# Seventy-two dummy products between the last expert columns of an eight-core decoder layer

## The chip, the cores and the metric

The kernel runs as one launch on the 8 cores of one Trainium2 chip, which form two dies of four. Each core has TensorE (matrix products, PE in the rows), VectorE (DVE), ScalarE (ACT), GpSimd (POOL), and SyncE (SP), which issues most of the transfers; 16 DMA engines per core move data between memory (HBM) and the on-chip memory (SBUF). Products land in PSUM, which has eight banks. The metric is device microseconds of the slowest core.

## The reference

One layer of a decoder over 256 tokens of width 1024: a mixing sub-layer with two groups of heads, a cross-attention on 256 memory tokens, and a channel mixer that looks experts up (PEER). What the change touches is the last of the three, cut to its core:

```python
q = (xc @ w_q).reshape(T, 8, 2, 128)                       # 8 heads, two half queries
sc = einsum('thpc,hpnc->thpn', q, sub_keys)                # 128 keys for each half
top_s, top_i = top_k(sc, 16)                               # then 16 of the 16 x 16 sums
experts, g = ..., softmax(best_s)                          # 16 experts for each token and head
ue, ve = u[experts], v[experts]                            # rows of 1024 floats each
act = gelu(einsum('td,thkd->thk', xc, ue))
y = einsum('thk,thkd->td', g * act, ve)
```

## The kernel before

Each core owns 32 tokens and computes everything for them. The projections and the attentions take the first 135 us or so; TensorE is fed there from a ring of weights that SyncE loads.

**The experts.** 32 tokens by 8 heads by 16 experts make 4096 rows of `u` and of `v`. With 4 heads of 32 tokens on the 128 partitions they form 32 columns (`COLS`): 2 halves of the heads by 16 experts. For each column j GpSimd issues one indirect DMA (line 431) that gathers for every partition the row of `u` and that of `v` side by side, 1 MB, into one of 12 slots (`gathered`, a view of the tile `room`). The last four columns, 28 to 31, are gathered in two halves (line 438): first the four `u` halves, then the four `v` halves. A gather waits until an earlier one has landed, so that about four are under way, and for j of 12 and more until column j - 12 has been used (`v_used`).

**VectorE** multiplies each `u` row with the token's vector and sums it (`dot_group`, line 1417). ScalarE applies gelu to a group of columns (line 1027), and VectorE multiplies by the gates and spreads the weights into a 128 x 32 matrix for each column (`weigh_group`, line 1427, tile `spread`, which lies in `k_memt`), which raises `spread_ready` once for a group. Groups (`SPANS`) have four columns up to column 27, and then two: 28 with 29, and 30 with 31.

**TensorE** runs the loop at line 767 over the columns in order. For column j it waits for `spread_ready` of its group and for the landing of the `v` rows, and issues four products (line 773): `spread` of the column is stationary, and a quarter of the `v` rows, 128 x 256, moves. All columns accumulate in bank 5 of PSUM. The last product of a column raises `v_used`. When all 32 columns are in, VectorE adds the residual (line 1453), and four small transfers store the output. In float32 a product takes two pairs of a weight load and a matmul in the records, so a column is 8 rows of the profile and a group of four columns 32.

**`keep_warm(n, b)`** (line 571) issues n products of the identity with itself, 128 x 128, into bank b, that nobody reads. The kernel calls it four times already: 6 at its start, 9 after the rows of x are turned, 3 and 2 around the output projection of the cross-attention: 20 products, 40 rows of the profile.

TensorE takes its instructions in program order; nothing but that order and the two waits decides when a column's products start.

Of the kernel before, what the change touches and what calls it, by code (L numbers as in the profile page):

```python
# [85 lines left out]
COLS = 2 * TOPK  # L86
# [39 lines left out]
def hybrid_layer(nc, x, mem, weights, keys, ffn_gain_row, cols, consts, uv_rows, out):  # L126
    with ExitStack() as ctx:
# [204 lines left out]
        def landed(engine, table, j):  # L332

            if table == "v" and j >= COLS - HALVED:
                engine.wait_ge(v_half_done[j - (COLS - HALVED)], 16)
            else:
                engine.wait_ge(gather_done[j % GSLOTS], 16 * (j // GSLOTS + 1))
# [106 lines left out]
        def _(pe):  # L444
# [321 lines left out]
            peer_scores(1)  # L766


            for j in range(COLS):
                pe.wait_ge(spread_ready, SPAN_OF[j] + 1)  # L770
                landed(pe, "v", j)
                for q in range(QUADS):
                    ins = pe.matmul(ps[q * OWN:(q + 1) * OWN, 5, 0:FQ], spread[:, j, :],  # L773
                                    gathered[j % GSLOTS][:, D + q * FQ:][:, 0:FQ], start=(j == 0), stop=(j == COLS - 1))
                ins.then_inc(v_used, 1)

        @block.scalar
        def _(act):
# [742 lines left out]
```

## Time and profile before

| | us |
|---|---|
| median of 3 runs | 235.78 |
| the three runs | 233.64, 235.78, 239.68 |
| the profiled execution | 235.16 |
| span of its slowest core (core 6) | 232.8 |
| spans of the eight cores | 229.9 to 232.8 |
| busy on core 6: TensorE / VectorE / ScalarE / GpSimd | 142.0 / 128.5 / 66.7 / 45.5 |

The span runs from the first to the last instruction of a core; the profiled execution's time is 2.4 us longer than the longest span. Each row of a timeline is a run of like instructions: its start, its length, the engine, the line, the operation, how many, and in brackets the idle time ahead of it and what ended it. A row of the windows gives, for one stretch, the busy time of each engine with its count, then the clock that TensorE was granted (1.00 is 2.4 GHz, 0.50 is 1.2 GHz; in between, a stretch had both), the busy share of the DMA engines, and what they moved in GB/s.

### The profile page before, as it was taken

The numbers are of one execution on the slowest core, as the hardware profiler recorded it, in microseconds if no ns is written. First come the engines' busy times: TensorE is split into PE (matmuls) and PEld (weight loads), VectorE is DVE, ScalarE is ACT, GpSimd is POOL, SyncE is SP. The second block draws the span as 40 slices with busy tenths as digits, with TensorE's granted clock in tenths as the row PEclk, the third lists the DMA queues.
The fourth block names the chain that finished last, engine by engine and source line by source line (L and its number), as shares of the span: only waits on it lengthen the run. The fifth ranks groups of instructions, "written<-read, shape, count | busy, mean of one in ns | idle before, by whom it ended". The sixth has DMA issues, their size and how long they took to land.

```text
span 232.6 us, 3825 instructions; the slowest of 8 cores (229.9 to 232.8 us)
## 1 busy us (share of the span) xinstructions
PE 142.0 (61%) x1486; PEld 99.8 (43%) x1486; DVE 128.5 (55%) x431; ACT 66.7 (29%) x167; POOL 45.5 (20%) x52
## 2 busy tenths in 40 slices
PE   5999799988889995589885234104440506060633
PEld 4889689867666883378552012002110202020200
DVE  0299785478545527311248679989535444353740
ACT  2870498557555550301022362020000000000000
POOL 3100000000000000000006133223444334368500
PEclk9999999999999999558998755755775555557557
DMA  6999999999999999999998999999999999999980
GB/s 154 256 331 316 328 326 318 318 338 325 340 278 377 321 321 335 334 345 285 337 287 258 306 328 335 341 342 325 341 347 332 340 344 331 340 337 323 299 294 26
DMA packets 11473, 72.46 MB, mean 312 GB/s; under 512 B 1344, under 2 KB 1600, under 8 KB 3776
## 3 DMA queue, kind: packets, MB, share of 16 engines
q1 hardware_dynamic: 6176, 38.61, 51.7%
q0 software_dynamic: 5184, 33.56, 43.2%
q8 instruction: 11, 0.18, 0.3%
q10 hardware_dynamic: 96, 0.07, 0.1%
q14 instruction: 6, 0.05, 0.1%
HBM read 72.10 MB, written 0.13 MB: 310 GB/s over the span
## 4 chain that ended last, share of the span: by engine, by line
DMA 40%; DVE 23%; PE 20%; ACT 7%; issue 5%; POOL 1%; POOLq 1%; SPq 1%; DVEq 0%; ACTq 0%
DMA room<-uv_rows,expert_i 20%; DMA room<-weights 16%; DMA room<-uv_rows,halved_i 5%; DVE room L1417 4%; PE ps L466 4%; PE ps L699 3%; DVE junk L1363 3%; PE ps L544 2%; PE ps L514 2%; PE ps L773 2%; ACT w_hi L840 2%; POOL room L438 1%; PE ps L551 1%; DVE ring_lo L1080 1%; PE ps L479 1%
## 5 line engine op out<-in xcount | busy, mean ns | idle before, releaser
L773 PE MATMUL ps<-room,k_memt 128*32 128x256 f32 x256 | 29.6, 631 | 63.7 <-DVE k_memt L1427 59.3
L1417 DVE SCALAR_TENSOR_TENSOR room<-room,mem_rows 128x1024 f32<-128x1024 f32 x32 | 38.7, 1225 | 29.5 <-DMA room<-uv_rows,expert_i 28.0
L773 PEld LDWEIGHTS ps<-room,k_memt 128*32 128x32 f32 x256 | 10.6, 165 | 82.3 <-DVE k_memt L1427 64.9
L431 POOL DMA_INDIRECT room<-uv_rows,expert_i x28 | 32.1, 1146 | 51.4 <-DMA room<-uv_rows,expert_i 40.2
L1027 ACT ACTIVATE acts<-dots 128x4 f32<-128x4 f32 (+1 forms) x9 | 1.8, 205 | 70.6 <-DVE room L1417 70.6
L341 POOL TENSOR_TENSOR stage<-stage 128x4 f32<-128x4 f32 x1 | 0.2, 199 | 111.3 <-DVE stage L1346 111.3
L1080 DVE TENSOR_TENSOR ring_lo<-room,w_hi 128x2048 fp32r<-128x2048 f32 x6 | 13.7, 2289 | 10.9 <-ACT w_hi L840 10.9
L466 PE MATMUL ps<-stage,x_rows 128*128 128x256 f32 x64 | 14.8, 384 | 1.5 <-ACT room L819 1.5
L544 PE MATMUL ps<-room,turned 128*32 128x256 f32 x192 | 12.8, 415 | 3.1 <-DMA room<-weights 2.9
L466 PEld LDWEIGHTS ps<-stage,x_rows 128*128 128x128 f32 x64 | 11.9, 190 | 4.2 <-ACT room L819 2.3
L840 ACT ACTIVATE w_hi<-room 128x2048 fp32r<-128x2048 f32 x5 | 9.6, 1915 | 6.1 <-DMA room<-weights 6.1
L438 POOL DMA_INDIRECT room<-uv_rows,halved_i x8 | 10.3, 1282 | 3.9 <-PE ps L773 1.9
L544 PEld LDWEIGHTS ps<-room,turned 128*32 128x32 f32 x192 | 6.5, 116 | 7.8 <-issue 4.4
L1086 DVE SCALAR_TENSOR_TENSOR x_lo<-ps,gain,x_hi 128x128 fp32r<-128x128 f32 x16 | 4.4, 343 | 9.8 <-ACT x_hi L845 9.8
L819 ACT ACTIVATE room<-ps,gain 128x256 f32<-128x256 f32 x16 | 6.6, 469 | 4.6 <-PE ps L466 4.6
L574 PE MATMUL ps<-ident 128*128 128x128 f32 x40 | 6.8, 331 | 1.7 <-POOL ident L401 1.7
L526 PE MATMUL ps<-room,turned 128*32 128x128 f32 x192 | 6.9, 298 | 0.6 <-DVE turned L1282 0.6
L574 PEld LDWEIGHTS ps<-ident 128*128 128x128 f32 x40 | 6.4, 247 | 1.7 <-POOL ident L401 1.7
L699 PE MATMUL ps<-mprobs_t,mem_rows 128*128 128x128 f32 x32 | 6.4, 393 | 0.7 <-DVE mprobs_t L1305 0.7
L699 PEld LDWEIGHTS ps<-mprobs_t,mem_rows 128*128 128x128 f32 x32 | 6.3, 304 | 1.1 <-DVE mprobs_t L1305 1.1
L551 PE MATMUL ps<-ident,parts_sb 128*128 128x128 f32 x9 | 2.8, 353 | 5.9 <-ACT parts_sb L864 4.8
L1363 DVE SCALAR_TENSOR_TENSOR junk<-const,stage 128x54 f32<-128x54 f32 (+1 forms) x31 | 6.2, 254 | 0.1
(211 smaller groups left out, 256.4 us busy)
## 6 DMA issues: line engine op xcount, KB each, us to landing
room<-weights SPq DMA_DIRECT2D x31, 1024.0 KB, 17.3
x_rows<-x SPq DMA_DIRECT2D x2, 512.0 KB, 5.9
room<-weights SPq DMA_DIRECT2D x2, 512.0 KB, 9.6
mem_rows<-mem SPq DMA_DIRECT2D x1, 1024.0 KB, 26.2
stage<-keys SPq DMA_DIRECT2D x1, 1024.0 KB, 14.2
const<-consts SPq DMA_DIRECT2D x1, 619.0 KB, 27.0
normed<-x SPq DMA_DIRECT2D x4, 128.0 KB, 9.7
gain_row<-ffn_gain_row SPq DMA_DIRECT2D x1, 512.0 KB, 12.9
```

Source lines behind the costliest of these rows:

```text
L431: pool.indirect_dma_start(out=place, out_offset=None, in_=uv_rows, in_offset=bass.IndirectOffsetOnAxis(ap=expert_i[:, j // TOPK, j % TOPK: ...
L438: pool.indirect_dma_start(out=place[:, w * D:(w + 1) * D], out_offset=None, in_=halves, in_offset=bass.IndirectOffsetOnAxis(ap=halved_i[:, ...
L466: ins = pe.matmul(ps[:, b, k % 2 * SEQ:][:, 0:SEQ], x_rows[:, s, k * P:(k + 1) * P], weighed[s], start=(s == 0), stop=(s == 1))
L526: ins = pe.matmul(ps[c * OWN:(c + 1) * OWN, b, 0:P], turned[:, 4 * a + k, :], raw_of(n)[:, k, c * P:(c + 1) * P], start=(first and k == 0) ...
L544: ins = pe.matmul(ps[c * OWN:(c + 1) * OWN, b, 0:2 * P].rearrange("p (u n) -> p u n", u=2), turned[:, 4 * a + k, :], both[:, :, k, c * P:( ...
L574: pe.matmul(ps[:, b, 0:P], ident[:], ident[:], start=True, stop=True)
L699: ins = pe.matmul(ps[:, 6 + k // 4, (k % 4) * P:][:, 0:P], mem_rows[:, s, k * P:(k + 1) * P], mprobs_t[:, s, :], start=(s == 0), stop=(s = ...
L773: ins = pe.matmul(ps[q * OWN:(q + 1) * OWN, 5, 0:FQ], spread[:, j, :], gathered[j % GSLOTS][:, D + q * FQ:][:, 0:FQ], start=(j == 0), stop ...
L840: act.activation(hi_of(n), raw_of(n), ACT.Copy).then_inc(w_hi_ready, 1)
L1080: dve.tensor_tensor(lo_of(n), raw_of(n), hi_of(n).bitcast(F32), ALU.subtract).then_inc(w_lo_ready, 1)
L1363: step.on(dve.scalar_tensor_tensor(match[:, k, 0:n], iota_cand[:, 0:n], best_at[:, half, k:k + 1], cand_id[:, half, 0:n], ALU.is_equal, AL ...
L1417: dve.scalar_tensor_tensor(row, row, 1.0, x_rep, ALU.mult, ALU.mult, accum_out=dots[:, j:j + 1]).then_inc(dots_done, 1)
```

## The change

A table gives for five columns a number of dummies, and the loop over the columns issues them into bank 7 behind the column's last product: 36 behind column 23, 16 behind 27, 10 behind 28, 6 behind 29 and 4 behind 30. Everything else is as it was.

```diff
+            AT_END = {COLS - 9: 36, COLS - 5: 16, COLS - 4: 10, COLS - 3: 6, COLS - 2: 4}
             for j in range(COLS):
                 pe.wait_ge(spread_ready, SPAN_OF[j] + 1)
                 landed(pe, "v", j)
                 for q in range(QUADS):
                     ins = pe.matmul(ps[q * OWN:(q + 1) * OWN, 5, 0:FQ], spread[:, j, :],
                                     gathered[j % GSLOTS][:, D + q * FQ:][:, 0:FQ], start=(j == 0), stop=(j == COLS - 1))
                 ins.then_inc(v_used, 1)
+                keep_warm(AT_END.get(j, 0), 7)
```

On TensorE, at the end of the program, the order of the matmuls changes as follows. Line 773 is the column product before and line 774 the same after, four for a column, and line 574 is the dummy; what stands here counts each product once.

```order
 L744 MATMUL ps<-stage 32x128 x8
-L773 MATMUL ps<-room,k_memt 32x256 x128
+L774 MATMUL ps<-room,k_memt 32x256 x96
+L574 MATMUL ps<-ident 128x128 x36
+L774 MATMUL ps<-room,k_memt 32x256 x16
+L574 MATMUL ps<-ident 128x128 x16
+L774 MATMUL ps<-room,k_memt 32x256 x4
+L574 MATMUL ps<-ident 128x128 x10
+L774 MATMUL ps<-room,k_memt 32x256 x4
+L574 MATMUL ps<-ident 128x128 x6
+L774 MATMUL ps<-room,k_memt 32x256 x4
+L574 MATMUL ps<-ident 128x128 x4
+L774 MATMUL ps<-room,k_memt 32x256 x4
```

The row of 128 products is cut in six: 24 columns, 4 columns, and then four single ones, with dummies between the pieces. No instruction of another engine moves.

## Rows read from the trace of the kernel before

**Rows 1.** The page, part 2: busy tenths in 40 slices of 5.8 us

```profile
PE   5999799988889995589885234104440506060633
PEclk9999999999999999558998755755775555557557
```

**Rows 2.** Chain that ended last, core 6, from 217 us: start, us, what

```profile
217.57 10.47 DMA room<-uv_rows,halved_i
228.04 0.14 issue
228.18 1.11 PE ps L773 x8
...
229.38 0.42 DVE mem_rows L1453
```

**Rows 3.** Timeline of TensorE, core 6, columns 20 to 31

```profile
204.65 3.64 PE L773 MATMUL ps<-room,k_memt 128*32 128x256 f32 x32 [9.51 <-DVE k_memt L1427]
217.28 3.64 PE L773 MATMUL ps<-room,k_memt 128*32 128x256 f32 x32 [8.99 <-DVE k_memt L1427]
224.41 1.08 PE L773 MATMUL ps<-room,k_memt 128*32 128x256 f32 x8 [3.50 <-DMA room<-uv_rows,halved_i]
225.70 2.31 PE L773 MATMUL ps<-room,k_memt 128*32 128x256 f32 x16 [0.20 <-DMA room<-uv_rows,halved_i]
228.18 1.08 PE L773 MATMUL ps<-room,k_memt 128*32 128x256 f32 x8 [0.17 <-DMA room<-uv_rows,halved_i]
```

**Rows 4.** Windows, core 6: us, PE, PEld, DVE, ACT, POOL busy, PEclk, DMA share, GB/s

```profile
204.65:208.29 3.64, 3.64 (x32) 1.38 (x32) 1.23 (x2) 0.00 (x0) 1.65 (x2) 0.50 0.99 320
208.30:211.70 3.40, 0.00 (x0) 0.00 (x0) 1.23 (x2) 0.00 (x0) 2.07 (x3) 0.98 1.01 342
211.70:217.20 5.50, 0.00 (x0) 0.00 (x0) 2.90 (x7) 0.21 (x1) 4.59 (x4) 0.51 0.96 324
217.28:220.92 3.64, 3.64 (x32) 1.38 (x32) 2.71 (x6) 0.20 (x1) 1.60 (x1) 0.50 0.95 282
220.92:224.41 3.49, 0.00 (x0) 0.03 (x1) 2.47 (x4) 0.11 (x1) 0.00 (x0) 0.50 0.95 344
224.41:229.26 4.85, 4.32 (x32) 0.90 (x32) 0.39 (x2) 0.10 (x1) 0.00 (x0) 0.50 0.26 105
```

**Rows 5.** Timeline of TensorE, core 6: dummies (L574) and products of 32-wide weights

```profile
1.71 2.93 PE L574 MATMUL ps<-ident 128*128 128x128 f32 x12 [1.71 <-POOL ident L401]
...
106.27 0.83 PE L574 MATMUL ps<-ident 128*128 128x128 f32 x6
107.04 1.93 PE L724 MATMUL ps<-room,own_mem 128*32 128x256 f32 x32
...
109.79 0.61 PE L574 MATMUL ps<-ident 128*128 128x128 f32 x4
```

**Rows 6.** One line, L574, core 6: durations ns min/median/max, first and last start

```profile
L574 PE MATMUL ps<-ident x40: 275/275/580, 1.7 to 110.1; 128*128 128x128 f32 x40
```

**Rows 7.** Windows, core 6, where the clock held and where it fell

```profile
110.56:120.40 9.84, 6.94 (x90) 4.17 (x90) 2.75 (x18) 1.51 (x6) 0.24 (x2) 1.00 0.99 343
122.50:127.10 4.60, 0.00 (x0) 0.00 (x0) 4.01 (x29) 1.43 (x7) 2.13 (x3) 0.94 0.85 217
127.20:130.45 3.25, 3.25 (x32) 1.55 (x32) 2.67 (x17) 0.48 (x1) 0.00 (x0) 0.58 1.00 303
```

**Rows 8.** Timeline of TensorE, core 7, columns 24 to 31

```profile
214.48 3.64 PE L773 MATMUL ps<-room,k_memt 128*32 128x256 f32 x32 [8.72 <-DVE k_memt L1427]
223.15 1.08 PE L773 MATMUL ps<-room,k_memt 128*32 128x256 f32 x8 [5.02 <-DVE k_memt L1427]
...
226.91 1.08 PE L773 MATMUL ps<-room,k_memt 128*32 128x256 f32 x8 [0.17 <-DMA room<-uv_rows,halved_i]
```

**Rows 9.** Spans and mean granted clock of two other cores

```profile
core 2: 232.6 us, clock 0.786
...
core 7: 231.5 us, clock 0.782
```

**Rows 10.** Windows 70 to 80 us, cores 6 and 7

```profile
70.00:80.00 10.00, 9.78 (x71) 7.32 (x70) 5.28 (x19) 6.23 (x18) 0.00 (x0) 1.00 1.01 332
70.00:80.00 10.00, 9.78 (x71) 7.31 (x70) 5.31 (x18) 6.07 (x18) 0.00 (x0) 1.00 1.00 337
```

**Rows 11.** Timeline of GpSimd, core 6: the last gather that it issues

```profile
217.57 1.60 POOL L438 DMA_INDIRECT room<-uv_rows,halved_i  x1 [0.30 <-issue]
```

**Rows 12.** Timeline of TensorE, core 6: waits for weights, 110 to 129 us

```profile
113.85 1.93 PE L544 MATMUL ps<-room,turned 128*32 128x256 f32 x32 [1.36 <-DMA room<-weights]
...
127.20 3.25 PE L544 MATMUL ps<-room,turned 128*32 128x256 f32 x32 [4.82 <-DMA room<-weights]
```

## The prediction

> **What bounds the kernel now.** I read the profile from its end backwards. The chain of waits of core 6, the slowest, closes with a transfer [rows 2]: the last half gather, issued at 217.57 us and landed at 228.04. Behind it stand only the eight rows of column 31 on TensorE (1.11 us), VectorE's last addition (0.42 us) and the stores; 232.8 less 229.26, when column 31 ends [rows 3], leaves 3.54 us that the change does not touch. Next the slices [rows 1]: from the middle of the span on, TensorE is busy for less than half of its time, in bursts, and the clock hovers between 5 and 8 tenths.
>
> The timeline gives the bursts [rows 3]. Columns 20 to 23 and 24 to 27 take 3.64 us each and wait 9 us for VectorE's `spread`; columns 28 to 31 come singly, 1.25 us apart (from 224.41, 225.70 and 228.18, with two in the row between), and each waits for its own half gather. The windows put the clock beside it [rows 4]: 0.50 in both bursts and in the tail. After the first burst it was 0.98 for 3.40 us, in which TensorE had nothing to do, and fell again. So TensorE does work at half clock here; but in the tail the landing of each gather releases it, and of a faster column only the last can shorten the end.
>
> **Prices.** A dummy at full clock: the six rows of three dummies take 0.83 us [rows 5] and a single row 0.275 us [rows 6], so (0.83 - 0.275)/5 = 0.111 us a row, 0.222 us a dummy. The four rows give (0.61 - 0.275)/3 = 0.112, the same. At half clock: (2.93 - 0.58)/11 = 0.214 us a row, 0.427 us a dummy. A column at half clock: (3.64 - 1.08)/24 = 0.107 us a row [rows 3], so 0.85 us, and 0.23 us until its last result is out. At full clock I take half of it, 0.43 us; 32 rows of the same shape on 32-wide weights took 1.93 us there [rows 5] against 3.64 us.
>
> **Behind column 23, 36 dummies.** On core 6 the burst's issue ends at 204.65 + 3.41 = 208.06. The clock rose there just then, so 36 x 0.222 = 8.0 us, until 216.05: before 217.28, when columns 24 to 27 are released. On a core where the burst does not raise the clock, the dummies begin at half. Bound: the burst of 3.64 us passed wholly at 0.50 [rows 4], another of 3.25 us had a mean of 0.58 [rows 7], so some 2.7 of it at half. With at most 3.6 us more at half, 1.8 us of work is lost: until 217.9, or 0.6 us late. Columns 24 to 27 then take 1.7 us instead of 3.4, which pays for that. Nobody waits for these columns: a gather into a slot waits for the column 12 before it, the last one for column 19, which was used before, and the last gather is issued at 217.57 [rows 11] by other waits. I cost this part at nothing. The gain of 1.7 us is worth nothing either, because column 28 starts at its gather's landing.
>
> **Behind column 27, 16 dummies.** 217.28 + 1.71 + 16 x 0.222 = 222.54 us, 1.9 us before column 28. Hidden too, on core 7 as well: 214.48 + 5.26 = 219.74 against 223.15 [rows 8].
>
> **Behind 28, 29 and 30: 10, 6 and 4 dummies.** Here lies the price. Columns are 1.25 us apart; at full clock a column leaves 0.82 us, room for 3 dummies. Ten take 2.2 us. From column 28 on TensorE then waits for nothing any more: 4 x 0.43 + 20 x 0.222 + 0.22 = 6.4 us, all at full clock. The tail took 229.26 - 224.41 = 4.85 us before [rows 3]. Hence **+1.5 us** on core 6. Column 31's own speed-up (0.4 us) is in that sum; the other columns' is lost in the queue behind the dummies.
>
> **The clock when the tail begins.** This is the term that the trace of before does not show. Between the sixteenth dummy and column 28 TensorE idles 1.9 us on core 6 and 3.4 us on core 7. A wait of 1.36 us [rows 12] did not lower the clock, which was 1.00 in the whole stretch around it [rows 7]. One of 4.82 us did: 0.94 in it and 0.58 in the burst behind. Low end: it holds everywhere, nothing to add. High end: it falls and the tail stays at half throughout, 4 x 0.85 + 20 x 0.427 + 0.23 = 12.2 us, +7.3 us. Between them: it falls at the tail's start and comes back as in the bursts above, after 2.7 to 3.6 us; that loses 1.35 to 1.8 us, so +2.9 to +3.3 us. On core 6 alone the gap is nearer to the one that held. But cores 2 and 6 end within 0.2 us of each other [rows 9], core 7 has the longest gap and ends only 1.3 us earlier, and the slowest of eight counts: one fall among them is enough. I take **+2.9 us**, a fall on the slowest core.
>
> The Trainium skill has a rule on this (TensorE: Matmul & The Clock Gate, section "HAM oscillation — how this bites in real kernels"): waits for transfers between bursts put TensorE back to the slow clock, and every burst then starts slow. By it the gaps above end in a fall and the sum is the +2.9; by the row with the 1.36 us wait it would be +1.5. The same page (Part 1, on the peak-current limiter) also speaks against more dense products on all cores: 13 of 16 clock pulses once three cores of a die run them. By that the tail would be an estimated 7.9 us instead of 6.4. Cores 6 and 7 held a granted 1.00 with TensorE busy for 9.78 of 10 us [rows 10], so I leave it out.
>
> **Sum.** 235.16 us of the profiled execution + 2.9 = 238.1 us. That execution lies 0.6 us below the median of the runs shown, 235.78; against it the forecast is +1.0%.
>
> **Rivals.**
> *The clock holds* through the gaps on all late cores. For it: the 1.36 us wait. Against it: gaps of up to 3.4 us, eight cores. +1.5, 236.7 us.
> *The tail stays at half clock* on the slowest core: a fall, and no return before the end. Place: the gap ahead of column 28. It decides once the tail has spent 6.4 us at half clock: 3.2 us of lost work on top of the 1.5 make 4.7 us, 2%. For it: the 3.64 us burst at 0.50 throughout. Against it: the tail would be dense for longer than any burst here. 235.16 + 7.3 = 242.5 us.
> *The dummies don't raise the clock at all.* Then 36 of them last until 208.06 + 15.4 = 223.4, columns 24 to 27 until 226.8, the next 16 until 233.7, and the tail until 245.9: 16.6 us late, 251.8 us. Against it: the 12 rows at the kernel's start run at half and the rows after them at full [rows 1, 5, 6].
> *The landings absorb the dummies*: half gathers that come 2 us apart instead of 1.25 leave room for ten. Then only column 31 changes, 1.08 to 0.65 us: -0.4, 234.7 us. Against it: both cores' pitch of 1.25 us [rows 3, 8].
>
> **How the numbers follow.** A fall on the slowest core 0.45; the clock holds 0.34; the landings absorb 0.09; half clock to the end 0.09; no rise 0.03. A measurement of this kernel tells about 2% from no change. The first three cases lie within it, save for a small part of the first, where a fall comes late or returns late; the last two are slower. That gives faster 0.02, same 0.81, slower 0.17. The range leaves out no rise, most of half clock to the end, and of the absorbed case what lies lowest. Half a microsecond more on both sides stands for the spread of the runs: 235.5 to 241.3 us. Most of the chance has one sign, slower by 1.5 to 3.3 us.
>
> **What would show it.** Right: on core 6 dummies of column 23 end at 216 to 218 us; columns 24 to 27 take 1.9 us at a clock of 1.00; columns 29 to 31 start without an idle gap, right behind dummies, at 2.7, 4.4 and 5.7 us after column 28 where the clock is full; the chain that ended last runs back through L574 and L774 to the landing for column 28, not to the last landing; PE's end lies 6.4 to 8.2 us behind column 28's start. The wrong step is the tail's clock if its window shows 0.50 to the end, the prices if ten dummies take other than 2.2 us at 1.00, and the hidden parts if columns 24 to 27 start late by over 1 us or VectorE's and GpSimd's waits grow by TensorE. Less than +1 us with idle gaps ahead of columns 29 to 31 would say that the landings moved.

## The result: 1.4% slower

| | us |
|---|---|
| before, median of 15 runs | 233.34 (232.66 to 239.68) |
| changed, median of 15 runs | 236.56 (235.32 to 237.95) |
| ratio changed / before | 1.0139, 95% interval 1.0112 to 1.0167 |
| the profiled execution, and its longest span (core 7) | 237.95, 236.1 |

That is 3.2 us, under 2%, and the whole interval lies above 1. The times of before now have a median of 233.34; the execution that the forecast was added to, 235.16, lay 1.8 us above it.

The page of the changed kernel, part 2, in the same 40 slices as [rows 1], 5.9 us each:

```profile
PE   5979899999889986598893306005606050599994
PEclk9999999999999997559887555655665556578887
```

TensorE's row now ends in four 9s and a 4 where it had 0633, and the clock row ends in 8s, a level between the two (5 and 10 tenths) that I had reckoned with. The timeline of TensorE on core 7, the slowest (start, length, what; line 774 is a column, 574 a dummy), answers to [rows 3, 8]:

```profile
203.60 3.64 PE L774 MATMUL ps<-room,k_memt 128*32 128x256 f32 x32 [8.95 <-DVE k_memt L1429]
207.17 10.12 PE L574 MATMUL ps<-ident 128*128 128x128 f32 x72
217.23 2.31 PE L774 MATMUL ps<-room,k_memt 128*32 128x256 f32 x32
219.47 4.56 PE L574 MATMUL ps<-ident 128*128 128x128 f32 x32
223.96 0.74 PE L774 MATMUL ps<-room,k_memt 128*32 128x256 f32 x8
224.62 2.95 PE L574 MATMUL ps<-ident 128*128 128x128 f32 x20
227.51 0.74 PE L774 MATMUL ps<-room,k_memt 128*32 128x256 f32 x8
228.17 1.88 PE L574 MATMUL ps<-ident 128*128 128x128 f32 x12
229.99 0.73 PE L774 MATMUL ps<-room,k_memt 128*32 128x256 f32 x8
230.65 1.35 PE L574 MATMUL ps<-ident 128*128 128x128 f32 x8
231.93 0.74 PE L774 MATMUL ps<-room,k_memt 128*32 128x256 f32 x8
```

Only the first row has idle time ahead of it. From 203.60 to 232.67 TensorE works through a queue. The four columns that took 3.64 us now take 2.31, and the single ones 0.74 instead of 1.08, as the change wants. But the tail, from column 28's start to column 31's end, takes 232.67 - 223.96 = 8.71 us where it took 4.85 [rows 3]. The windows of the same core (layout of [rows 4]) give the clock behind it:

```profile
217.23:219.50 2.27, 2.27 (x34) 1.07 (x33) 1.47 (x4) 0.20 (x1) 0.78 (x1) 0.81 0.95 328
223.96:232.67 8.71, 8.71 (x73) 6.20 (x72) 0.00 (x0) 0.00 (x0) 0.00 (x0) 0.81 0.06 22
```

0.81, neither 0.50 nor 1.00. And the transfers are over: DMA share 0.06. The chain of waits of core 7 says the same. In [rows 2] it closed with the landing of the last gather; now it runs back through products to VectorE's `spread` for column 20:

```profile
203.60 3.64 PE ps L774 x32
207.24 10.05 PE ps L574 x72
...
230.72 1.28 PE ps L574 x8
232.00 0.71 PE ps L774 x8
```

Three things were open: whether the 20 dummies of the tail or the 52 ahead of it carry the cost; where the 0.81 comes from and whether it is the cause; and whether the fall of the clock that I forecast, from 1.00 to 0.50 in the idle gap ahead of column 28, exists at all, since this profile has neither the gap nor the fall.

### The profile page after: what moved, and what is told of

The parts are those of the page before. It is cut to its first block, busy times and chain, and to the rows that moved or that the text cites. A ratio compares the mean times of both kernels' runs of the same rounds, so it can differ in the third digit from the quotient of the medians.

```text
span 236.1 us, 4113 instructions; the slowest of 8 cores (229.5 to 236.1 us)
## 1 busy us (share of the span) xinstructions
PE 159.6 (68%) x1630; PEld 119.3 (51%) x1630; DVE 128.3 (54%) x431; ACT 66.6 (28%) x167; POOL 45.1 (19%) x52
## 4 chain that ended last, share of the span: by engine, by line
DMA 39%; PE 35%; DVE 11%; ACT 6%; issue 5%; SPq 2%; POOL 0%; POOLq 0%; DVEq 0%; ACTq 0%
DMA room<-uv_rows,expert_i 30%; PE ps L574 9%; DMA room<-weights 9%; PE ps L455 5%; PE ps L466 4%; PE ps L774 4%; PE ps L699 3%; PE ps L544 3%; ACT w_hi L842 2%; DVE ring_lo L1082 1%; SPq L366 1%; PE ps L551 1%; PE ps L479 1%; PE ps L709 1%; PE ps L724 1%
## 5 line engine op out<-in xcount | busy, mean ns | idle before, releaser
L774 PE MATMUL ps<-room,k_memt 128*32 128x256 f32 x256 | 26.6, 577 | 50.2 <-DVE k_memt L1429 50.2
L774 PEld LDWEIGHTS ps<-room,k_memt 128*32 128x32 f32 x256 | 10.0, 154 | 64.2 <-DVE k_memt L1429 54.7
L431 POOL DMA_INDIRECT room<-uv_rows,expert_i x28 | 31.6, 1128 | 50.7 <-DMA room<-uv_rows,expert_i 38.1
L574 PE MATMUL ps<-ident 128*128 128x128 f32 x184 | 27.7, 318 | 1.7 <-POOL ident L401 1.7
L574 PEld LDWEIGHTS ps<-ident 128*128 128x128 f32 x184 | 26.2, 230 | 4.5 <-issue 2.8
L551 PEld LDWEIGHTS ps<-ident,parts_sb 128*128 128x128 f32 x9 | 1.2, 160 | 11.4 <-ACT parts_sb L866 9.0
```

The costliest lines, as they stand in the source:

```text
L431: pool.indirect_dma_start(out=place, out_offset=None, in_=uv_rows, in_offset=bass.IndirectOffsetOnAxis(ap=expert_i[:, j // TOPK, j % TOPK: ...
L574: pe.matmul(ps[:, b, 0:P], ident[:], ident[:], start=True, stop=True)
```

## The experiments

Two of the kernels are the kernel before. The others are the changed one, twice as it is and otherwise with another table. A core's tail is always column 28's start to column 31's end; in the three profiles of before it is 4.4 to 5.9 us, paced by landings. A core is "at 1.00" or "at 0.81" by the clock that it was granted in its bursts, and the clock "fell" where it went to 0.50 in the tail.

**Which dummies cost (and the clock of before).** Four kernels on one chip.

```diff
 # e0_before: the kernel before, unchanged
-AT_END = {COLS - 9: 36, COLS - 5: 16, COLS - 4: 10, COLS - 3: 6, COLS - 2: 4}
+AT_END = {COLS - 4: 10, COLS - 3: 6, COLS - 2: 4}                              # e1_tail_only
+AT_END = {COLS - 9: 36, COLS - 5: 16}                                          # e2_head_only
+AT_END = {COLS - 9: 36, COLS - 5: 16, COLS - 4: 20, COLS - 3: 12, COLS - 2: 8} # e3_tail_doubled
```

Expected of the first:

> The kernel before, once more, for its clock. In the changed kernel's profile TensorE ran at a granted 0.81 on all cores from about 115 us on, before any of the new dummies. Theory L (that level is a thing of the execution, not of the dummies): this profile may show 0.81 too in its bursts after 115 us. Theory D (the dummies bring it): the bursts here rise to 1.00 only, as in the first profile. Both: 233 to 235 us.

Measured: 1.0018 (0.9998 to 1.0038), and no 0.81: its bursts rise to 1.00.

> Only the 10, 6 and 4 dummies behind columns 28 to 30. Theory T (these 20 carry the cost, and the other 52 only keep the clock up for them): the tail starts at half clock, so it is longer than the changed kernel's 8.7 us by 0 to 1.5 us; 3.3 to 5.5 us slower than before, ratio 1.014 to 1.024. Theory H (the 36 and 16 carry most of the cost, since columns 24 to 27 and 28 start late): under 1.5 us slower, ratio below 1.007.

Measured: 1.0215 (1.0190 to 1.0240). In Theory T's range. With 52 dummies fewer it is no cheaper than the change was in any comparison (1.0139 to 1.0199). Its core 6 is the slowest; windows there:

```profile
222.68:226.10 3.42, 3.42 (x19) 2.61 (x20) 0.24 (x2) 0.00 (x0) 0.00 (x0) 0.50 0.29 116
226.10:231.60 5.50, 5.50 (x55) 3.88 (x54) 0.00 (x0) 0.00 (x0) 0.00 (x0) 1.00 0.00 0
```

The tail starts at half clock and does 19 rows in 3.42 us, then 55 in 5.50 us. On the eight cores it takes 9.0 to 9.9 us. So this price is that of 20 dummies in a tail that begins at half clock, not of the 20 at full clock.

> Only the 36 and 16 dummies behind columns 23 and 27. Theory T: column 28 may start 1 us after its gather's landing, but columns 28 to 31 take about 0.55 us each and catch up with the landings 1.25 us apart; column 31 ends 0.7 us after its landing instead of 1.1; ratio 0.997 to 1.001. Theory H: ratio above 1.006.

Measured: 0.9983 (0.9959 to 1.0006), as Theory T had it. On every core each of the four last columns starts 0.13 or 0.14 us behind its landing, so 36 and 16 dummies hold nothing up at 1.00. The slowest, core 5:

```profile
217.50 3.84 PE L574 MATMUL ps<-ident 128*128 128x128 f32 x32
222.66 0.64 PE L774 MATMUL ps<-room,k_memt 128*32 128x256 f32 x8 [1.32 <-DVE k_memt L1429]
...
227.06 1.08 PE L774 MATMUL ps<-room,k_memt 128*32 128x256 f32 x8 [0.57 <-DMA room<-uv_rows,halved_i]
```

Nor is anything clearly won, as the interval includes 1. On six cores, this one among them, column 31 takes 1.00 to 1.08 us, as at half clock before; the 0.4 us that it could gain came on one core in full.

> 36 and 16 as in the change, and 20, 12 and 8 behind columns 28 to 30: 20 more dummies in the tail. Theory T: all 20 lie on the end, at 0.222 us each at full clock 4.4 us more than the changed kernel, at the 0.288 us that they took in its profile 5.8 us more: ratio to before 1.033 to 1.040. Theory H: the tail's dummies are partly hidden behind landings, under 3 us more, ratio below 1.028.

Measured: 1.0366 (1.0341 to 1.0390). Six cores at 1.00 throughout have a tail of 11.87 us, two where the clock fell first one of 13.49. Against the change's 7.40 at 1.00 (below) that is 4.47 us for 20 dummies, 0.223 us each. In time, 1.0366 against the change's 1.0139 to 1.0199 is 3.9 to 5.3 us more. Every dummy of the tail lies on the end.

**The clock ahead of the tail, the fit, the order.** Four kernels on another chip. The first is the change itself.

```diff
-AT_END = {COLS - 9: 36, COLS - 5: 16, COLS - 4: 10, COLS - 3: 6, COLS - 2: 4}   # as is: e4_change_again
+AT_END = {COLS - 9: 36, COLS - 5: 24, COLS - 4: 10, COLS - 3: 6, COLS - 2: 4}   # e5_gap_filled
+AT_END = {COLS - 9: 36, COLS - 5: 22, COLS - 4: 3, COLS - 3: 3, COLS - 2: 3}    # e6_fitted
+AT_END = {COLS - 9: 36, COLS - 5: 16, COLS - 2: 20}                             # e7_all_behind_30
```

> The change once more, for its clock. The first profile had 0.81 on every core from 115 us on, and no idle time ahead of column 28; the four executions since had 1.00. Theory F (a fall of the clock in the gap ahead of column 28 on the slowest core): this profile shows 1.00 in the bursts, a gap of 1 to 3 us ahead of column 28, and on one or more late cores 0.50 behind it, with a tail of 7.7 to 8.3 us there and 6.4 us elsewhere. Theory L (the 0.81 level is what costs): the level shows again and the tail takes 8.7 us. Both: ratio 1.011 to 1.017.

Measured: 1.0199 (1.0176 to 1.0222), a little above the range. Both ways occur, on different cores; each tail without 0.81 is about 1 us longer than Theory F had it. Cores 2 to 5 had 0.81, no gap, and tails of 8.71 us. Cores 0, 1, 6 and 7 had 1.00 and gaps of 1.36, 2.24, 2.68 and 2.06 us ahead of column 28; on 1 and 6 the clock fell and the tail took 9.03 us, on 0 and 7 it held and the tail took 7.40. The three slowest are core 5 (0.81, 234.3 us), 6 and 1 (fallen, 234.1 and 234.0).

> The change with 24 dummies behind column 27 instead of 16, so that TensorE is busy 1.8 us longer ahead of column 28. Theory F: no clock falls on a late core, its tail takes 6.4 us at 1.00: 1 to 2 us less than the change, ratio to before 1.005 to 1.010. Theory L: the gap was not there (no idle time ahead of column 28), eight dummies more start the tail 1.8 to 2.3 us later: ratio 1.020 to 1.026. A third way, that 1.00 holds and the gap was harmless: ratio as the change's, 1.014, or up to 1 us more.

Measured: 1.0251 (1.0221 to 1.0281): Theory L for the time. Six cores had 0.81, and column 28 started up to 4.5 us after it could. Core 3 is the slowest, and TensorE has no idle time in its windows:

```profile
206.00:222.00 16.00, 16.00 (x131) 14.66 (x131) 9.54 (x20) 0.61 (x3) 7.92 (x7) 0.78 0.97 312
224.87:233.60 8.73, 8.71 (x73) 6.20 (x72) 0.00 (x0) 0.00 (x0) 0.00 (x0) 0.81 0.01 2
```

On the two cores at 1.00 the filled gap did what Theory F says: no fall, 7.40 us. More dummies are no cure: at 0.81 they overrun on all six cores, and on core 4, at 1.00, column 28 was 1.1 us late too.

> 36 behind column 23, 22 behind 27, and only 3, 3 and 3 behind columns 28 to 30, which take 0.67 us at full clock and fit beside a column's 0.43 us into the 1.25 us between two landings. Theory of the queue: nothing waits behind a dummy, and column 31 takes 0.64 us instead of 1.08: 0.4 us faster than before, ratio 0.996 to 1.000. Rival: the dummies in the tail cost as in the change by their number, 9 of 20: +1.4 us, ratio 1.006.

Measured: 1.0113 (1.0082 to 1.0144). Neither theory: the interval lies above both the range and the rival's 1.006. At 1.00, column and three dummies came 1.43 us apart and not 1.10, so they just overran the 1.25 us between landings. Cores 2 and 3 had 0.81. The chain of core 3, the slowest, has one queue again, and a column with its three dummies takes 0.67 + 1.01 = 1.68 us:

```profile
217.44 6.09 PE ps L574 x44
223.53 0.67 PE ps L774 x8
224.20 1.01 PE ps L574 x6
```

Column 28 started 1.9 us late there, behind 22 dummies that took 6.1 us instead of 4.9.

> 36 and 16 as in the change, but all 20 dummies of the tail behind column 30. Theory of the queue: columns 28 to 30 go at the pace of their landings (2.5 us) and leave no room used, then 20 x 0.222 = 4.4 us at full clock or up to 8.5 at half, then column 31: 7.7 to 8.8 us of tail at full clock, 1.3 to 2.4 us more than the change, ratio 1.020 to 1.028. Rival (only the number of dummies counts): as the change, 1.014.

Measured: 1.0232 (1.0208 to 1.0255). In the range, but the times don't decide against the rival: the change itself had 1.0199 on this chip, not 1.014, and the two intervals overlap. The tails do. The one core at 1.00 throughout took 8.76 us where the change takes 7.40: behind columns 28 and 29 there is room that this order leaves empty. Where the clock fell between the single columns the tail took up to 11.36 us, so this order also costs by the clock.

**What the extra microsecond is, and the change beside before.** Four kernels on a third chip.

```diff
 # e8_before_again: the kernel before; e11_change_third: the change
-AT_END = {COLS - 9: 36, COLS - 5: 16, COLS - 4: 10, COLS - 3: 6, COLS - 2: 4}
+AT_END = {COLS - 9: 28, COLS - 5: 12, COLS - 4: 1, COLS - 3: 1, COLS - 2: 1}  # e9_few_in_tail
+AT_END = {COLS - 9: 36, COLS - 5: 16, COLS - 4: 20}                            # e10_all_behind_28
```

> The kernel before, for the 0.81 level. Three profiles of kernels with dummies behind column 23 had it on some or all cores from 113 to 116 us on, one of them the change itself; two profiles of before had not, nor had two others with dummies. Theory L (the level comes and goes whatever the kernel): it may show here too. Theory D (something in the changed kernels brings it): 1.00 again on all cores. One profile without it proves neither.

Measured: 0.9988 (0.9958 to 1.0018), no 0.81.

> 28 behind column 23, 12 behind 27, and one each behind 28, 29 and 30. A column and one dummy take 0.43 + 0.22 us and some 0.3 us for the two changes between the 32-wide and the 128-wide weights at full clock, under the 1.25 us between landings, and at 0.81 too. Theory: no column waits behind a dummy on any core, the last column may be at full clock: ratio 0.996 to 1.001. Rival (dummies of the head or the one behind each column still delay something): over 1.003.

Measured: 1.0027 (1.0005 to 1.0048), at the edge between the two. The theory assumed full clock. With 28 and 12 dummies the gaps ahead of column 28 are 2 to 3.6 us on seven cores, and on these seven the clock fell before column 31. Core 4, the slowest:

```profile
223.87 0.77 PE L774 MATMUL ps<-room,k_memt 128*32 128x256 f32 x8 [0.21 <-DMA room<-uv_rows,halved_i]
224.57 0.80 PE L574 MATMUL ps<-ident 128*128 128x128 f32 x2
225.30 1.08 PE L774 MATMUL ps<-room,k_memt 128*32 128x256 f32 x8
226.31 0.80 PE L574 MATMUL ps<-ident 128*128 128x128 f32 x2
```

At half clock a column and one dummy are 226.31 + 0.73 - 225.30 = 1.74 us: even one dummy does not fit into 1.25.

> 36 and 16 as in the change, and all 20 dummies of the tail behind column 28. Theory S (each change between column products and dummies costs 0.15 to 0.2 us, so that the change's tail took 7.4 us at full clock where 6.4 was worked out): four such changes fewer, the tail takes 6.7 to 6.8 us on cores at 1.00, 7.9 us on cores at 0.81. Theory N (the extra microsecond is something else, as the landings): 7.4 us as in the change. Ratio to before 1.010 to 1.017.

Measured: 1.0139 (1.0099 to 1.0178), and the tail is 6.73 us on the six cores at 1.00 throughout, 8.36 on the two where the clock fell. Theory S in size at 1.00; its figure for 0.81 met no core. Core 1:

```profile
221.11 0.64 PE L774 MATMUL ps<-room,k_memt 128*32 128x256 f32 x8 [1.17 <-DMA room<-uv_rows,halved_i]
221.68 4.73 PE L574 MATMUL ps<-ident 128*128 128x128 f32 x40
226.34 1.50 PE L774 MATMUL ps<-room,k_memt 128*32 128x256 f32 x24
```

The same products with four changes of kind fewer save 7.40 - 6.73 = 0.67 us, 0.17 us for each change, on the mean of both directions. Dummies and columns differ in the width of their weights (128 and 32) and in their bank of PSUM (7 and 5); which of the two costs was not tested.

> The change a third time, beside the three others. By the two profiles so far: 7.4 us of tail on a core at 1.00 throughout, 8.7 at 0.81, 9.0 where the clock falls in the gap ahead of column 28 and returns. Ratio 1.013 to 1.020, by which of these the late cores are in.

Measured: 1.0163 (1.0123 to 1.0204), no 0.81. Five cores took 7.40 us, three with a fall 8.97 and 9.03, and the two slowest, cores 2 (233.6 us) and 6 (233.5), are among these three. Core 2, timeline and windows:

```profile
221.00 0.64 PE L774 MATMUL ps<-room,k_memt 128*32 128x256 f32 x8 [2.68 <-DMA room<-uv_rows,halved_i]
221.57 4.12 PE L574 MATMUL ps<-ident 128*128 128x128 f32 x20
225.62 0.64 PE L774 MATMUL ps<-room,k_memt 128*32 128x256 f32 x8
...
222.50:224.50 2.00, 2.00 (x11) 2.00 (x11) 0.00 (x0) 0.00 (x0) 0.00 (x0) 0.50 0.14 45
```

and core 0, where the gap was half as long and the clock held:

```profile
221.01 0.64 PE L774 MATMUL ps<-room,k_memt 128*32 128x256 f32 x8 [1.26 <-DMA room<-uv_rows,halved_i]
221.58 2.50 PE L574 MATMUL ps<-ident 128*128 128x128 f32 x20
224.01 0.64 PE L774 MATMUL ps<-room,k_memt 128*32 128x256 f32 x8
```

The columns 28 start within 0.01 us of each other; the next ones are 1.61 us apart, from the ten dummies' clock alone. This is the fall that I forecast, on the slowest core.

## Why the prediction was right, and where it was not

The sign and the place of the cost came true, and the size nearly: +2.9 us forecast, +3.2 measured in the first comparison (3.8 and 4.6 in the others, their ratios times 233). The forecast of 238.1 is 1.5 us too high, as its base, one execution of before, lay 1.8 us too high. By its steps:

- **The price lies behind columns 28 to 30.** Shown: without those 20 the rest is 0.9983, with only those 1.0215, with twice those 1.0366.
- **36 and 16 dummies cost nothing.** Right at 1.00 (column 28 never late in the profiles of the second kernel and the last). Wrong at 0.81: in the first profile column 28 was 0.3 to 1.3 us late. I had bounded this part only by a late rise of the clock.
- **A dummy takes 0.222 us.** Measured 0.223 at 1.00.
- **The tail at full clock, 6.4 us.** This term was mis-sized: 7.40, so +2.55 us and not +1.5. The missing part is six changes between columns and dummies, 6 x 0.17 = 1.0 us. [Rows 5] had a trace of it: three dummies, priced at 0.67 us, have the next product start 107.04 - 106.27 = 0.77 us after them.
- **A fall of the clock on the slowest core, and a return.** The mechanism is real: 9.03 against 7.40, 1.63 us, inside the 1.35 to 1.8 that I gave it, and in the third profile of the change it is what the two slowest cores have. The rule that I quoted from the Trainium skill (TensorE: Matmul & The Clock Gate, "HAM oscillation — how this bites in real kernels") holds for five of the twelve gaps in the second and third profiles; behind the other seven, of 0.5 to 2.1 us, the clock stayed at 1.00. A fall was not what happened in the first profile, which has no gap to fall in.
- **The 13/16 level left out.** This step failed. [Rows 10] showed 1.00 at 70 to 80 us with TensorE busy for 9.78 of 10 us, and I took that for the whole execution. The first profile has 0.81 on all eight cores, two others on six and four, two on two. At 0.81 the tail took 8.71 us, and column 28 was late. The same page of the Trainium skill (Part 1, peak-current limiter) names such a level, and these traces have it; the tail that I estimated from it, 7.9 us, lacks the six changes, and with them would be 8.9.

So a core pays +2.55, +3.9 or +4.2 us by its clock, against core 6's 4.85 before, plus what column 28 is late. That the time rose by 3.2 to 4.6 us fits the slowest of eight, whose last landings differ by 3 to 7 us between cores. How that maximum comes out of the three cases was not measured. In the first profile column 31 of core 7 starts 5.4 us behind its landing, where it was 0.14 before, yet the time rose by less: the latest core's last landing came at 224.9 to 226.5 us in the three profiles of the change and at 227.1 to 228.0 in those of before. Whether that is chance or an effect of the change stays open.

The nearness of +2.9 to +3.2 is therefore in part luck. The cost of a fall was right and a term of the tail was 1.0 us short; in the first profile another cause, the 0.81, stood in place of the fall and cost about as much: 8.71 us of tail and up to 1.3 us of lateness against 9.03. It is not needed for the rise: in the third comparison, whose profile has none of it, the change cost 3.8 us.

**Open:** what brings 0.81. It starts between 113 and 116 us on each core that has it, long before the first dummy that was added:

```profile
108.00:113.00 5.00, 4.55 (x70) 2.67 (x70) 1.22 (x5) 0.03 (x1) 0.00 (x0) 1.00 1.02 415
116.00:121.00 5.00, 4.71 (x58) 2.57 (x60) 4.55 (x37) 0.68 (x3) 3.01 (x4) 0.81 0.66 179
```

(windows of the first profile of the change, core 6). The profiles of the first and the third four kernels, before among them, have none of it, those of the second four all have it on some cores; kernels with the same dummies stand on both sides. That speaks for the chip or the moment and against the dummies, but before was not profiled beside the second four. The mean clocks of the runs that were not profiled add to it: a core of before has 21 to 34 us at 1.00 behind 115 us in its profiles, and at 0.81 these would lower its mean by an estimated 0.017 to 0.028, from the usual 0.787. Under 0.765 lay 21 of 88 cores of before beside the second four, and 3 of 336 beside the others. So before probably has the level there too, without a dummy of the change. In the first comparison the level was not everywhere either: in the fourteen other runs of the change 42 of 112 cores have a mean clock of 0.808 or more, which in the second and third profiles only cores without 0.81 have.

No version beats before. The one without dummies in the tail is equal to it within the interval.

## What to carry to other kernels

Work that keeps a clock up stands in the same queue as the work that it is for. In these runs it was free only where the next real product waited longer than the dummies took at the clock that the core had, and that clock is not known beforehand; behind the last waits, 1.25 us apart, even one dummy (1.74 us with its column at half clock) is too long. And ask first whether the engine's speed is what the end waits for: here each column waited for a landing, so full clock could give 0.4 us, and the change cost eight to eleven times that.

## What the runs showed of the hardware

- A granted clock of 0.81 on some cores and 1.00 on others of one execution. It went by pairs of neighbours: cores 2 and 3 alone, 0 and 1 alone, 2 to 5, all but 4 and 5. The Trainium skill (TensorE: Matmul & The Clock Gate, Part 1, peak-current limiter) tells of whole dies of four; these profiles show pairs, and the measurement decides.
- Each change between the column products (32-wide weights, bank 5) and the dummies (128-wide weights, bank 7) costs 0.17 us at full clock, over rows that otherwise follow 0.054 and 0.111 us apart.
- In the profiles of the change, gaps of 0.5 to 2.1 us ahead of column 28 left the clock at 1.00 on seven cores, and gaps of 1.8 to 2.7 us were followed by 0.50 on five, and the two kinds overlap from 1.8 to 2.1 us.
